# First expert group gathered pair by pair, a weight place used again, and scatters spread over the next pair's steps

## The chip, the cores and the metric

One core of a Trainium2 chip runs the whole program. The metric is the time of one execution on the device in microseconds, as the median of several runs. The profile is of one execution, taken by the hardware profiler; its times count from the span's start.

## What is computed

Two layers over 256 tokens of width 2048. Each layer has a mixer (layer 0: mLSTM and gated linear attention; layer 1: sparse attention), a layer norm, a mixture of experts and a second layer norm. Only the experts matter here:

```python
def moe_ffn(x, router_w, router_bias, w_gate, w_up, w_down):
    aff = jax.nn.sigmoid(jnp.einsum('btd,de->bte', x, router_w))
    ...
    hg = jnp.einsum('btd,edf->btef', x, w_gate)
    hu = jnp.einsum('btd,edf->btef', x, w_up)
    h = (jax.nn.silu(hg) * hu) * comb[..., None]
    return jnp.einsum('btef,efd->btd', h, w_down)
```

There are 16 experts of inner width 512, and each token goes to two experts of one group of four. `comb` holds a token's shares and is zero for all other experts. All weights are float32, so a layer's experts are 201 MB that have to be read once.

## The kernel before

**Rounds, groups, pairs, steps.** The kernel gives each expert room for 64 tokens (`CAP`) a round; these inputs need one round. A round has two groups of eight experts, a group four pairs (`GPAIRS`), a pair twelve steps (`STEPS`). Each step uses one block of weights of 2 MiB that holds a part of both experts of the pair: steps 0 to 7 are the gate and up projections in turn (k in four quarters `m`, `bank` 0 gate and 1 up, `project`, L1124), steps 8 to 11 the down projection. With pairs x = 0 to 7 a layer has 96 steps, and the text counts them from 0 to 95 where it speaks of the stream (step 12 is step 0 of pair 1).

**Places for weights.** A block goes into one of six places in rotation, three in `arena2` and three in `ring` (`step_slot`, L527). The opening pair has two more, in `arena`: step 0 at 0 and step 7 behind it (`OWN_PLACE`, L37). SP issues all loads in order of the steps (`load_step`, L627). Before each it waits on the semaphore `step_used`, which TensorE raises after every step, until the step that had the place is done. While the mixer's last projections run, eight blocks are loaded ahead in an order written out by hand (L688 to L696).

**Tokens.** In the first group the tokens of a pair are gathered as rows: `tokens_as_rows` (L1094) multiplies the pick matrix with the high and low parts of a quarter of the hidden rows, a copy (`rows_kept`) puts the quarter into shared memory, `turn_rows` (L1109) transposes it in four pieces, and a second copy (`turned`) puts it back as columns. Even quarters are copied by ScalarE, odd ones by VectorE, through PSUM banks 6 and 7. The places are columns `i * 128` of two tensors over all pairs: `xc_lo` (k 0 to 7) in `hT`, `xc_hi` (k 8 to 15) in `arena` at 0, that is, where step 0's weights lie. In all later groups `gather_tile` (L1084) gathers k-tiles for the four pairs at once, four tiles ahead of each two steps.

**Results.** The down projection leaves a pair's result in banks 2 to 5. While the next pair runs, ScalarE makes the high part (`rows_hi`, L1655), VectorE the low part (`rows_lo`, L2364), TensorE scatters both to the tokens (`scatter`, L1116), and VectorE adds them into `acc` (`add`, L2368), one quarter of the columns after the other. The first scatter stands ahead of the pair's first step, the second behind its fourth step, the third behind its eighth, the fourth behind the transposes of the hidden rows. `acc`, which starts as the scaled hidden rows, lies where step 7 of the opening pair has its weights; two adds of VectorE and two scalings of ScalarE fill it between pairs 0 and 1 (L1711 to L1715, L2434 to L2441).

**Order.** Each engine runs its instructions in the order in which they are written; `pair` (L1136 for TensorE, L1664 for ScalarE, L2374 for VectorE) is that order written out by hand, and semaphores (`full`, `drained`, `pT_ready`, `h_ready`, ...) link the engines. In the opening pair TensorE gathers two quarters, then transposes the picks, then turns both quarters, and only then runs step 0:

```python
if first and i == 0 and m % 2 == 0:
    for c in range(m, m + 2):
        turn_rows(0, c)
if first:
    pe.wait_ge(s["drained"][m % 2], turned_at(i, 2 * (m // 2) + 1) + 1)
```

## Time and profile before

| | |
|---|---|
| Runs | 1746.27, 1745.79, 1742.66 us |
| Median | 1745.79 us |
| Span of the profiled execution | 1738.9 us |
| Its own time | one of the runs or near them, so 3.8 to 7.4 us above its span |
| TensorE busy (span share) | 1613.1 us (93%) |
| VectorE, ScalarE, GpSimd busy | 734.5, 476.6, 19.2 us |
| DMA | 538 MB, 309 GB/s on average |

The two expert stages are the stretches from about 430 to 900 us and from about 1250 to 1720 us. TensorE is busy nearly all the time in all stages, and the DMA engines are in the expert stages. A busy TensorE is matmuls in flight and not its limit, and an average over stages says little about any of them.

### The profile page before, as it was taken

How to read it: one execution, taken by the hardware profiler on the slowest of the kernel's cores; microseconds unless marked ns; L12 is line 12 of the kernel's file. 1: busy time of each engine (PE TensorE's matmuls, PEld its weight loads, DVE VectorE, ACT ScalarE, POOL GpSimd, SP SyncE). 2: the span in 40 equal slices, each digit the busy share in tenths (PEclk: the TensorE clock that was granted, in tenths of full speed). 3: DMA queues.
4: the chain of work that ended last, by engine and by line, in shares of the span. 5: the costliest groups of instructions: out<-in, count | busy, mean ns of one | idle time of the engine just before them, and what ended most of it. 6: DMA issues, size and time to landing. Idle time of an engine off the chain costs nothing.

```text
span 1738.9 us, 18658 instructions
## 1 busy us (share of the span) xinstructions
PE 1613.1 (93%) x7351; PEld 951.7 (55%) x7351; DVE 734.5 (42%) x1237; ACT 476.6 (27%) x707; POOL 19.2 (1%) x38
## 2 busy tenths in 40 slices
PE   8999999997999999898879999999799999989985
PEld 7888887885433435333238788878543343533322
DVE  6675555656322212111157797656622122111116
ACT  5665445433111101100034345553211010100000
POOL 1000000000000000000000000000000000000000
PEclk9999999998999999999999999999799999999998
DMA  9666554786799999999994565539499999999996
GB/s 274 172 182 182 168 160 140 266 334 238 317 399 421 421 416 422 384 421 421 421 364 141 155 182 159 159 127 387 197 363 412 421 421 416 421 390 422 421 419 243
DMA packets 133542, 538.14 MB, mean 309 GB/s; under 512 B 19392, under 2 KB 20032, under 8 KB 87120
## 3 DMA queue, kind: packets, MB, share of 16 engines
q1 hardware_dynamic: 132880, 532.75, 80.5%
q0 software_dynamic: 576, 4.19, 0.7%
q8 instruction: 59, 0.97, 0.2%
q14 instruction: 27, 0.22, 0.0%
HBM read 534.82 MB, written 2.10 MB: 309 GB/s over the span
## 4 chain that ended last, share of the span: by engine, by line
PE 82%; DMA 8%; DVE 7%; ACT 2%; issue 1%; SPq 0%; DVEq 0%; POOL 0%
PE ps L1132 21%; PE ps L807 12%; PE ps L1212 12%; PE ps L809 12%; PE ps L808 11%; DMA ring<-in_moe_w_up 5%; DMA arena<-in_moe_w_down 2%; PE ps L1121 2%; PE ps L788 2%; PE ps L1122 1%; PE ps L1090 1%; PE ps L1105 1%; PE ps L1113 1%; DVE arena L2372 1%; PE ps L1091 1%
## 5 line engine op out<-in xcount | busy, mean ns | idle before, releaser
L807 PE MATMUL ps<-w_lo,x_hi 128*128 128x512 f32 x880 | 349.7, 397 | 7.4 <-DVE x_lo L2495 1.8
L1921 DVE TENSOR_TENSOR w_lo<-ring,w_hi 128x1024 fp32r<-128x1024 f32 x224 | 270.2, 1222 | 181.4 <-ACT w_hi L1442 179.9
L808 PE MATMUL ps<-w_hi,x_hi 128*128 128x512 f32 x880 | 343.6, 390 | 0.0
L1442 ACT ACTIVATE w_hi<-ring 128x1024 fp32r<-128x1024 f32 x224 | 235.8, 1059 | 306.4 <-PE ps L809 291.5
L2372 DVE TENSOR_TENSOR arena<-ps,arena 128x512 f32<-128x512 f32 x120 | 78.0, 686 | 396.2 <-PE ps L1122 396.2
L807 PEld LDWEIGHTS ps<-w_lo,x_hi 128*128 128x128 f32 x880 | 165.8, 188 | 46.3 <-issue 8.4
L1132 PE MATMUL ps<-ring,arena 128*64 128x512 f32 x768 | 170.1, 594 | 15.9 <-DMA ring<-in_moe_w_up 8.2
L808 PEld LDWEIGHTS ps<-w_hi,x_hi 128*128 128x128 f32 x880 | 166.0, 189 | 33.5 <-issue 0.5
L1212 PE MATMUL ps<-arena 128*64 128x512 f32 x768 | 175.9, 609 | 2.4 <-ACT arena L1701 1.7
L809 PE MATMUL ps<-w_hi,h_lo 128*128 128x512 f32 x384 | 150.5, 392 | 0.0
L1662 ACT ACTIVATE y_hi<-ps 128x512 fp32r<-128x512 f32 x60 | 33.9, 596 | 380.9 <-PE ps L1122 214.6
L1132 PE MATMUL ps<-arena,hT 128*64 128x512 f32 x576 | 129.1, 600 | 2.6 <-DVE hT L2354 1.9
L1132 PEld LDWEIGHTS ps<-ring,arena 128*64 128x64 f32 x768 | 54.3, 137 | 127.5 <-issue 102.5
L1212 PEld LDWEIGHTS ps<-arena 128*64 128x64 f32 x768 | 54.1, 140 | 107.6 <-issue 104.5
L1132 PE MATMUL ps<-ring,hT 128*64 128x512 f32 x448 | 105.4, 625 | 2.4 <-DVE hT L2354 2.4
L809 PE MATMUL ps<-w_hi,x_lo 128*128 128x512 f32 x256 | 99.8, 390 | 0.0
L1132 PEld LDWEIGHTS ps<-arena,hT 128*64 128x64 f32 x576 | 40.9, 138 | 85.4 <-issue 82.5
L809 PEld LDWEIGHTS ps<-w_hi,h_lo 128*128 128x128 f32 x384 | 72.7, 189 | 15.4
L1121 PE MATMUL ps<-y_hi,pick_T 128*128 128x512 f32 x120 | 57.8, 481 | 24.0 <-DVE y_lo L2366 22.6
L1132 PEld LDWEIGHTS ps<-ring,hT 128*64 128x64 f32 x448 | 32.5, 146 | 69.5 <-issue 66.3
L2382 DVE COPY arena<-ps 64x1 f32<-64x1 f32 x32 | 5.0, 156 | 141.9 <-ACT pick_T L1677 141.7
L1132 PE MATMUL ps<-arena 128*64 128x512 f32 x256 | 58.4, 597 | 2.1 <-issue 1.7
(354 smaller groups left out, 1583.7 us busy)
## 6 DMA issues: line engine op xcount, KB each, us to landing
arena<-in_moe_w_down SPq DMA_DIRECT2D x96, 1024.0 KB, 14.6
ring<-in_moe_w_up SPq DMA_DIRECT2D x44, 2048.0 KB, 18.3
arena<-in_moe_w_gate SPq DMA_DIRECT2D x32, 2048.0 KB, 15.4
ring<-in_moe_w_gate SPq DMA_DIRECT2D x32, 2048.0 KB, 16.9
ring<-in_ab_w_in SPq DMA_DIRECT2D x96, 512.0 KB, 3.7
arena<-in_moe_w_up SPq DMA_DIRECT2D x20, 2048.0 KB, 14.4
ring<-in_moe_w_down SPq DMA_DIRECT2D x32, 1024.0 KB, 17.1
ring<-in_c_w_in SPq DMA_DIRECT2D x64, 512.0 KB, 3.6
```

Of the source, the lines that this page charges most:

```text
L788: last = nc.tensor.transpose(t[0:m, n * P:n * P + k], src, ident[0:k, 0:k])
L807: nc.tensor.matmul(t, x_h, w_l[:, k, :], start=(opens and k == 0), stop=False)
L808: nc.tensor.matmul(t, x_h, w_h[:, k, :], start=False, stop=False)
L809: last = nc.tensor.matmul(t, x_l, w_h[:, k, :], start=False, stop=(ends_tiles(lay, n) and k == 1))
L1090: nc.tensor.matmul(t, h_hi[:, tt, mine], pick8[:, tt, :], start=(tt == 0), stop=False)
L1121: nc.tensor.matmul(t, to, y_hi[:, c % 2, :], start=True, stop=False)
L1132: last = nc.tensor.matmul(ps[bank][e * CAP:(e + 1) * CAP, :], xc(k)[:, at:at + CAP], w[:, e, kk, :], start=(k == 0), stop=(k == KT - 1), s ...
L1212: last = nc.tensor.matmul(ps[2 + 2 * half + c][e * CAP:(e + 1) * CAP, :], hT_e[:, j, e * CAP:(e + 1) * CAP], w[:, e, jj, c * BANK:(c + 1) ...
L1442: act.activation(high_unit(n), raw_unit(lay, n)[0], ACT.Copy).then_inc(w_hi_ready, 1)
L1662: act.activation(y_hi[:, c % 2, :], ps[2 + c][:, :], ACT.Copy).then_inc(s["y_hi_ready"], 1)
L1921: v.tensor_tensor(lo, raw, high_unit(n).bitcast(FP32), ALU.subtract).then_inc(w_lo_ready, 1)
L2372: v.tensor_tensor(d, ps[6 + tt][:, :], d, ALU.add).then_inc(s["drained"][tt], 1)
```

## The change

The tokens of the first group lie pair by pair: `xp_lo` (in `hT`) holds pairs 0 and 1, `xp_hi` (in `arena` at 0) pairs 2 and 3. So place A stays free for weights until pair 2's tokens come, and takes steps 0, 8 and 15; place B takes step 7. `OPENING` lists the place of each of the first 24 steps. The first step is an up step (`STEP_BANK`), and it and its followers run after single quarters. The first pick covers only the opening pair's two experts. The next pair's gathers and the elder pair's scatters stand behind single steps. In later groups, eight tiles are gathered ahead of step 0 and the others one step ahead of their use.

```diff
-OWN_PLACE = {0: 0, 7: SLOT}
+OWN_PLACE = {"A": 0, "B": SLOT}
+OPENING = ["A", 2, 3, 4, 5, 0, 1, "B", "A", 2, 3, 4, 5, 0, 1, "A"] + [(n - 2) % 6 for n in range(16, 2 * STEPS)]
+STEP_BANK = (1, 0, 0, 1, 0, 1, 0, 1)
...
+        xp_lo = hT[:, :].rearrange("p (i k j) -> p i k j", i=2, k=KT)
+        xp_hi, _ = carve(arena, 0, [2, KT, P])
...
+        def elder_step(n):
+            return [m for m in range(n) if OPENING[m] == OPENING[n]][-1]
...
                 if not opening(x):
                     sp.wait_ge(M[lay]["step_used"], STEPS * x + st - 5)
-                elif st >= 8:
-                    sp.wait_ge(M[lay]["step_used"], st - 6)
+                elif x > 0 or st >= 8:
+                    sp.wait_ge(M[lay]["step_used"], elder_step(STEPS * x + st) + 1)
...
-                        load_step(lay, 0, 0, (1, 7, 2, 3)[(n - UNITS[lay] + 12) // 3])
-                early, late = (4, 5) if lay == 0 else (5, 4)
+                        load_step(lay, 0, 0, (5, 7, 6, 1)[(n - UNITS[lay] + 12) // 3])
+                early, late = (2, 3) if lay == 0 else (3, 2)
...
-                for st in (0, late, 6, *range(8, STEPS)):
+                for st in (0, late, 4, *range(8, STEPS)):
                     load_step(lay, 0, 0, st)
-                load_pairs(lay, 1, 0)
+                for st in range(STEPS):
+                    load_step(lay, 2, 1, st)
+                load_pairs(lay, 2, 0)
```

TensorE's `pair`, as it is after the change:

```diff
+                    if opens:
+                        tokens_as_rows(0, 0)
+                        pe.wait_ge(s["shares_ready"], 1)
+                    else:
                         pe.wait_ge(s["hT_ready"], x)
...
+                    if opens:
+                        turn_rows(0, 0)
+                    elif i == 0:
+                        for k in range(8):
+                            gather_tile(g, k)
+                    for st in range(8):
+                        if st % 2 == 0 and first:
+                            pe.wait_ge(s["drained"][st // 2 % 2], turned_at(i, 2 * (st // 4) + 1) + 1)
...
+                        if st == 1:
                             pe.wait_ge(s["pT_ready"], x + 1)
                             pe.wait_ge(s["comb_ready"], x + 1)
+                        project(x, i, st, first)
+                        if opens and st < 6:
+                            if st % 2 == 0:
+                                tokens_as_rows(0, st // 2 + 1)
+                            else:
+                                turn_rows(0, st // 2 + 1)
+                        elif not opens and i == 0:
+                            if st == 1:
+                                add_elder(2)
+                            if st in (1, 3):
+                                for k in range(4 * (st // 2) + 8, 4 * (st // 2) + 12):
+                                    gather_tile(g, k)
+                        elif i > 0 and st < 3:
+                            add_elder(st)
+                        elif i > 0 and first and i < GPAIRS - 1 and 3 <= st < 7:
+                            for c in (0, 1) if st < 5 else (2, 3):
+                                if st % 2 == 1:
+                                    tokens_as_rows(i + 1, c)
+                                else:
+                                    turn_rows(i + 1, c)
+                    if opens:
+                        pe.wait_ge(s["rest_picked"], 1)
+                        for c in range(2):
+                            tokens_as_rows(1, c)
+                    else:
+                        add_elder(3)
                     pe.wait_ge(s["h_ready"], x + 1)
...
+                        if opens and st in (8, 10):
+                            for c in (0, 1) if st == 8 else (2, 3):
+                                turn_rows(1, c)
+                        if opens and st == 9:
                             for c in (2, 3):
+                                tokens_as_rows(1, c)
```

ScalarE copies all four quarters of the opening pair, with the high parts of quarters 2 and 3 between; its two scalings of `acc` go:

```diff
-                    if not elder:
+                    if opens:
                         turned(0, 0)
+                        for tt in range(TT):
+                            high(2, tt)
+                        rows_kept(0, 1)
+                        for tt in range(TT):
+                            high(3, tt)
+                        turned(0, 1)
                         for c in (2, 3):
-                            for tt in range(TT):
-                                high(c, tt)
-                        rows_kept(0, 2)
-                        turned(0, 2)
+                            rows_kept(0, c)
+                            turned(0, c)
...
-                    if i == 0:
-                        for tt in range(TT):
-                            act.wait_ge(s["acc_joined"], tt + 1)
-                            act.activation(acc[:, tt, :], acc[:, tt, :], ACT.Copy, scale=ALPHA).then_inc(s["acc_ready"], 1)
```

VectorE picks for two experts first and computes the shares after it; it joins `acc` behind the opening pair's hidden rows and multiplies by ALPHA in pair 1's adds:

```diff
+                pick_half(0, 0, 0, 2)
...
+                pick_half(0, 1, 0, 2).then_inc(s["pick_ready"], 1)
...
+                v.tensor_copy(comb_g[:, :, :], comb_r[:, :, 0:GROUP]).then_inc(s["shares_ready"], 1)
                 norm(1)
                 for tt in range(TT):
                     low(1, tt)
+                pick_half(0, 0, 2, GROUP)
+                pick_half(0, 1, 2, GROUP).then_inc(s["rest_picked"], 1)
...
+                        if joined:
+                            v.scalar_tensor_tensor(d, d, ALPHA, ps[6 + tt][:, :], ALU.mult, ALU.add).then_inc(s["drained"][tt], 1)
```

## Rows read from the trace of the kernel before

**Rows 1.** Windows of the first expert stage, core 0; columns in the first line.

```profile
core 0: us, PE busy (x) PEld busy (x) DVE busy (x) ACT busy (x) POOL busy (x), PEclk, DMA share, GB/s
430.00:442.00 12.00, 12.00 (x52) 6.54 (x54) 8.07 (x14) 2.42 (x5) 0.00 (x0) 0.81 0.00 1
430.00:870.00 440.00, 409.51 (x1816) 166.37 (x1818) 90.75 (x159) 46.55 (x79) 0.00 (x0) 0.97 0.97 400
490.00:500.00 10.00, 10.00 (x42) 3.57 (x42) 2.09 (x4) 0.60 (x1) 0.00 (x0) 0.87 0.89 338
500.00:620.00 120.00, 115.28 (x522) 45.97 (x520) 23.12 (x38) 12.30 (x22) 0.00 (x0) 0.97 1.01 422
620.00:700.00 80.00, 74.75 (x325) 35.88 (x322) 17.35 (x31) 8.43 (x15) 0.00 (x0) 1.00 1.02 419
700.00:740.00 40.00, 34.70 (x152) 13.73 (x153) 6.70 (x12) 3.75 (x7) 0.00 (x0) 0.96 0.94 380
```

**Rows 2.** Timeline of TensorE at each stage's end: start, duration, instruction, idle before.

```profile
873.22 3.65 PE L1132 MATMUL ps<-ring,arena 128*64 128x512 f32 x16 [1.29 <-DMA ring<-in_moe_w_up]
...
1692.40 3.65 PE L1132 MATMUL ps<-ring,arena 128*64 128x512 f32 x16 [1.32 <-DMA ring<-in_moe_w_up]
```

**Rows 3.** Windows of the second expert stage, same columns as rows 1.

```profile
1249.00:1262.50 13.50, 13.50 (x52) 6.68 (x54) 9.63 (x16) 3.50 (x6) 0.00 (x0) 0.70 0.01 1
1249.00:1690.00 441.00, 410.63 (x1820) 166.20 (x1822) 90.55 (x159) 46.55 (x79) 0.00 (x0) 0.97 0.97 400
```

**Rows 4.** Timeline of SP's queue: start, issue time, DMA.

```profile
495.82 0.37 SPq L638 DMA_DIRECT2D ring<-in_moe_w_gate  x1
...
531.25 0.37 SPq L638 DMA_DIRECT2D arena<-in_moe_w_gate  x1
...
1350.51 0.37 SPq L638 DMA_DIRECT2D arena<-in_moe_w_gate  x1
```

**Rows 5.** DMA issues at 495.82, 531.25, 1350.51, 1526.03: size, us to landing.

```profile
ring<-in_moe_w_gate SPq DMA_DIRECT2D x1, 2048.0 KB, 8.7
...
arena<-in_moe_w_gate SPq DMA_DIRECT2D x1, 2048.0 KB, 13.7
...
arena<-in_moe_w_gate SPq DMA_DIRECT2D x1, 2048.0 KB, 15.6
...
ring<-in_moe_w_gate SPq DMA_DIRECT2D x1, 2048.0 KB, 9.5
```

**Rows 6.** Timeline of TensorE in the opening pair.

```profile
434.75 10.52 PE L1132 MATMUL ps<-arena,hT 128*64 128x512 f32 x48
445.20 0.50 PE L1105 MATMUL ps<-h_hi,pick 128*128 128x512 f32 x1
...
447.24 3.65 PE L1132 MATMUL ps<-arena,hT 128*64 128x512 f32 x16
450.82 1.09 PE L1113 MATMUL ps<-ident,arena 128*128 128x128 f32 x8
```

**Rows 7.** Timeline of ScalarE in the opening pair.

```profile
429.08 0.58 ACT L1649 ACTIVATE hT<-ps 128x512 f32<-128x512 f32 x1
...
451.52 0.60 ACT L1653 ACTIVATE arena<-ps 128x512 f32<-128x512 f32 x1 [4.49 <-PE ps L1113]
```

**Rows 8.** Timeline of TensorE at the starts of pairs 1 and 4.

```profile
486.79 0.44 PE L1150 MATMUL ps<-ident,pick 128*128 128x128 f32 x2
...
489.47 0.80 PE L1121 MATMUL ps<-y_hi,pick_T 128*128 128x512 f32 x1 [1.91 <-DVE y_lo L2366]
...
657.99 0.44 PE L1150 MATMUL ps<-ident,pick 128*128 128x128 f32 x2
```

**Rows 9.** First gapless TensorE work in both layers, and the clock's rise.

```profile
429.95 0.80 PE L1105 MATMUL ps<-h_hi,pick 128*128 128x512 f32 x1 [2.03 <-DVE h_lo L2234]
...
1248.74 0.80 PE L1105 MATMUL ps<-h_hi,pick 128*128 128x512 f32 x1 [2.02 <-DVE h_lo L2234]
...
1257.00:1257.50 0.50, 0.50 (x4) 0.17 (x2) 0.47 (x2) 0.47 (x2) 0.00 (x0) 0.86 0.00 0
```

More of the change, by code:

```diff
@@ L564, in scatter_at @@
             if first:
-                return 8 * i + (4 if c == 3 and i < GPAIRS - 1 else c)
+                return 8 * i + (7 if c == 3 and i < GPAIRS - 1 else c)
             return 10 + 4 * (i - 1) + c
@@ L1137, in pair @@
                     x = GPAIRS * g + i
+                    opens = first and i == 0
                     def add_elder(c):
-                        if not (first and i == 0):
-                            scatter(x - 1, (i + 1) % 2, c, group_tiles(g) + scatter_at(first, i, c))
+                        scatter(x - 1, (i + 1) % 2, c, group_tiles(g) + scatter_at(first, i, c))
                     mine = slice(i * P, (i + 1) * P)
-                    if not (first and i == 0):
+                    if opens:
+                        tokens_as_rows(0, 0)
+                        pe.wait_ge(s["shares_ready"], 1)
+                    else:
                         pe.wait_ge(s["hT_ready"], x)
-                    else:
-                        for c in range(2):
-                            tokens_as_rows(0, c)
                     for tt in range(TT):
@@ L1191, in pair @@
                     last.then_inc(s["hT_full"], 1)
-                    if i > 0:
-                        add_elder(3)
-                    if gathers:
-                        for c in range(2):
-                            turn_rows(i + 1, c)
                     pe.wait_ge(s["hT_ready"], x + 1)
-                    if not (first and i == 0):
+                    if not opens:
                         pe.wait_ge(s["y_ready"], 4 * x)
@@ L1665, in pair @@
                     x = GPAIRS * g + i
-                    elder = not (first and i == 0)
-                    added = [group_tiles(g) + scatter_at(first, i, c) + 1 for c in range(2)] if i > 0 else None
-                    if elder and i == 0:
+                    opens = first and i == 0
+                    if not opens and i == 0:
                         rows_hi(x - 1, 2, group_tiles(g) - 1)
                         rows_hi(x - 1, 3, group_tiles(g))
-                    if i > 0:
-                        rows_hi(x - 1, 0)
-                        rows_hi(x - 1, 1)
-                    if not elder:
+                    if opens:
                         rows_kept(0, 0)
@@ L1685, in pair @@
                     elif i == 0:
-                        for k in range(0, 8, 2):
+                        for k in range(0, KT, 2):
                             gathered(g, k)
-                    if i > 0:
-                        rows_hi(x - 1, 2, added[0])
-                    if elder and i == 0:
-                        for k in range(8, KT, 2):
-                            gathered(g, k)
-                    if i > 0:
-                        rows_hi(x - 1, 3, added[1])
+                    else:
+                        rows_hi(x - 1, 0)
+                        rows_hi(x - 1, 1)
+                        for c in range(2, 4):
+                            rows_hi(x - 1, c, group_tiles(g) + scatter_at(first, i, c - 2) + 1)
+                        if first and i < GPAIRS - 1:
+                            for c in (0, 2):
+                                rows_kept(i + 1, c)
+                                turned(i + 1, c)
@@ L2371, in add, with join @@
                         d = acc[:, tt, c * BANK:(c + 1) * BANK]
-                        v.tensor_tensor(d, ps[6 + tt][:, :], d, ALU.add).then_inc(s["drained"][tt], 1)
+                        if joined:
+                            v.scalar_tensor_tensor(d, d, ALPHA, ps[6 + tt][:, :], ALU.mult, ALU.add).then_inc(s["drained"][tt], 1)
+                        else:
+                            v.tensor_tensor(d, ps[6 + tt][:, :], d, ALU.add).then_inc(s["drained"][tt], 1)
+                def join(tt):
+                    return v.tensor_tensor(acc[:, tt, :], h_hi[:, tt, :].bitcast(FP32), h_lo[:, tt, :].bitcast(FP32), ALU.add)
                 def pair(g, i, first):
                     x = GPAIRS * g + i
-                    elder = not (first and i == 0)
-                    at = {c: group_tiles(g) + scatter_at(first, i, c) for c in ((2, 3) if i == 0 else range(4))} if elder else None
-                    if not elder:
-                        rows_kept(0, 1)
+                    opens = first and i == 0
+                    joined = first and i == 1
+                    at = {c: group_tiles(g) + scatter_at(first, i, c) for c in ((2, 3) if i == 0 else range(4))} if not opens else None
                     v.wait_ge(s["pT_ready"], x + 1)
@@ L2383, in pair @@
                     ins.then_inc(s["comb_ready"], 1)
-                    if elder:
-                        for c in ((2, 3) if i == 0 else (0, 1)):
-                            rows_lo(x - 1, c)
-                    if not elder:
-                        turned(0, 1)
+                    if opens:
                         for c in (2, 3):
```

217 lines of the change are left out of this document (93 added, 124 removed).

## The prediction, made before the change was built

> **What bounds the kernel now.** I read the stretches of the first expert stage first, with each engine's busy time and the rate of the transfers. While the stream of expert weights runs undisturbed it moves 422 GB/s, and TensorE is busy in 115 of 120 us [rows 1]. Both look full, so a share of busy time decides nothing. What decides is who waits at the end of the stage, and that is TensorE, for the last weights: it sits idle 1.29 us until a transfer lands at 873.2 us, and 1.32 us at 1692.4 us in the second layer [rows 2]. The four down steps behind it draw on the same stream. So the stage ends when its 96 steps of weights (2 MiB each, steps 0 to 95) have streamed, and only time in which the stream stands still can be won back. At 400 GB/s on average over 440 us instead of 422, the first layer loses 440 x (1 - 400/422) = 22.9 us; the second loses 23.0 [rows 1, 3]. The stretches say where. Nothing moves for 12.0 us from 430 us and for 13.5 us in the second layer: all eight places are full and the first two steps are not done. Rates of 338 GB/s at 490 to 500 us and of 380 at 700 to 740 us lose another 2.0 and 4.0 us; those are places that came free too late [rows 1].
>
> **Prices.** A step's weights land 2.097 MB / 422 GB/s = 4.97 us after the ones before them [rows 1]. Issued when the queue has run dry, a load lands 8.7 us after its issue (step 18, issued at 495.82) [rows 4, 5], so a gap costs whatever issue + 3.7 us lies behind the landing before. Another dry load took 9.5 [rows 5], and less than the bare 4.97 it can't be; those are the ends. A step on TensorE takes (445.20 - 434.75)/3 = 3.48 us; eight gather matmuls take 2.04, so four take 1.02; four turns take 1.09/2 = 0.55 [rows 6]. A turn that a step waits for costs 0.70 (copy starts 0.70 after the turns) + 0.60 (ScalarE's copy) + 0.05 = 1.35 us [rows 6, 7]; the down projection's wait for the copied hidden rows has the same form and gets the same price. Pick transposes and shares take 489.47 - 1.91 - 486.79 = 0.77 us [rows 8]. A scatter is four matmuls of the gather's shape: 1.05 with its hand-over.
>
> **The opening pair.** Loading goes into the same eight places at the same points; only which step takes which place changes, and the steps needed first (0, 3, 4) come last. They land by 430 us, before use: nothing. On VectorE the first pick covers two experts instead of eight, the two low parts come ahead of it, and the shares after it. The sum of what is ahead of the second block's norm is nearly the same, so that norm starts where it did. ScalarE's first copy of rows stands behind the high parts that this norm feeds, so it stays at 429.08 us [rows 7]. That is what is late next: the gathers that now start sooner wait there, and so the earlier pick is worth nothing. From the copy's end at 429.66, four turns at half clock (1.1) and a copy (0.65) put step 0 at 431.4 us, against 434.75 before. The new wait for the shares holds up only the pick transposes, which have until that copy ends. The other picks (and the wait for them) are due 30 us later, ahead of pair 1's gather.
>
> TensorE runs at 1.2 GHz here. Before, it was at 2.4 GHz at most 4.8 us after it began to work without gaps in the first layer (429.95 to 434.75, from where three steps take 10.52) and 8.3 us after in the second (1248.74 to 1257.0) [rows 6, 9]. At half speed those cost 2.4 or 4.15 us; work just ahead of step 0 may take it to 1.5. I take 2.5, the first layer's value and a little, with 1.5 to 4.2 for the range. Step 0 is done at 431.4 + 3.48 + 2.5 = 437.4. Steps 1, 3 and 5 each follow a gather (+4.50), steps 2, 4 and 6 a turn (+4.83), step 7 nothing: 441.9, 446.7, 451.2, 456.0, 460.5, 465.4, 468.8. Then pair 1's gather 2.04, hand-over 1.35 and step 8: 475.7; with pair 1's turns and gather between: 480.3, 485.8, 490.4. TensorE is therefore later at the end of pair 0 than before (486.79 [rows 8]), although it starts sooner: three quarters wait singly for ScalarE.
>
> **Pair 1.** It no longer waits 1.91 us for the elder pair's low part [rows 8]: step 12 runs ahead of the first scatter, and 3.48 us cover the chain of two copies and two subtractions. Steps 12 to 16 end at 494.6, 499.1, 503.7, 508.2 and, after a gather, 513.7; steps 18 and 20 at 523.8 and 534.3.
>
> **The stream.** SP issues in order, each load behind the step that had its place; pair 1's loads are written out ahead of the loop, twelve more waits of the same kind. Step 8 takes place A behind step 0, one step sooner than before: issued 437.4, landed 446.1; 9 to 14 follow without a gap to 475.9. Step 15 (A again) needs step 8: issued 475.7, landed 484.4, a gap of 3.5; steps 16 to 23 stand behind that wait on SP, and none of them would be due sooner. Step 22 needs step 16: issued 513.7, landed 522.4, a gap of 3.2. Step 26 needs step 20: 534.3 + 8.7 = 543.0. Before, step 26 was issued at 531.25 and landed 13.7 later, at 544.95; in the second layer at 1350.51 + 15.6 = 1366.1 [rows 4, 5]. The second layer's opening lies 1248.74 - 429.95 = 818.8 us behind [rows 9], so its step 26 lands at 1361.8. That is 1.95 and 4.3 us sooner.
>
> **After step 26.** Pairs 1 and 2 take 0.77 + 12 x 3.48 + 3.15 + 6.26 + 2.40 = 54.3 us each, under the 59.6 that 12 landings take. Pair 3, without gathers but with two scatters of its own, takes 50.2, so pair 4 starts at about 649.3 us instead of 657.99 [rows 8]. Its first eight gathered tiles now stand ahead of its first step, four tiles later for that release, yet TensorE has gained 8.7 us by then, more than the stream (1.95 to 4.3) and those four tiles (4 x 1.02) together, so I expect no gap at 700 to 740. With none left, step 91 lands 65 x 4.97 = 323.05 us after step 26: 866.05 and 1684.85, against 873.1 and 1692.3 [rows 2]. The tail behind it is unchanged.
>
> **Beside other work.** The two ScalarE scalings of 2048 columns go; the scale goes into eight adds; the two joins (with a wait for all low parts, long there) move behind the first hidden rows, the rounds' bookkeeping behind pair 1. Queued behind the joins are pair 1's copies, due a step and a turn later. All lie beside steps of 3.48 us. Were that cover gone, a scatter would wait for two drains, 2 x 0.60 us. The bank order only swaps which product starts; the gate is complete one step before the end as before. GpSimd has nothing queued here.
>
> **Sum.** 7.05 + 7.45 = 14.5 us. The profiled execution's span is 1738.9 us; the runs shown have a median of 1745.79, 6.9 above, and the execution's own time is not among them by name. Span 1724.4, so 1731.3 us.
>
> The Trainium skill bears on one price: "DMA: Bandwidth & Descriptors", section "Anatomy of one DMA", puts the fixed cost of a transfer at about 2.0 us, fitted on another issue path. The load of step 18 shows 3.7 behind the previous landing and decides here [rows 5]; by the page's value each layer would end 1.7 us sooner and the time be 1727.9, an estimate.
>
> **Rivals.**
> *Only the later gap goes* (0.20). The clock comes up as late as in the second layer, the single hand-overs cost 0.3 us more, a dry load 0.8 more: 3 us a layer. Then step 26 is no sooner in the first layer, and the gain is 4.05 + 4.45 = 8.5: 1737.3.
> *Larger* (0.10). The clock's lower bound (1.0 us less) and dry loads at 7.3, between the two ends of the price (1.4 less): 2.4 us more per layer, 1726.5.
> *The opening swallows it* (0.08). Pairs 0 and 1 take 6 us more than counted, so that step 26 lands 4 us later than before in the first layer; what the later gap returns cancels it: 1743 to 1748.
> *Slower: the clock falls in the quarters' pauses* (0.07). Between turn and step TensorE idles some 0.8 us, three times, and again at the hand-over. If each pause put it back to 1.2 GHz, each would cost 2.4 to 4.15 us, 9.6 to 16.6 a layer. Beyond 7.1 us a layer the stream ends later than before: 2.5 to 9.5 us a layer, 1757.8 in the middle. For it: a stretch with the 1.91 us pause shows 0.87 of the clock. Against: 620 to 700 us holds pauses too and shows 1.00 [rows 1]. The Trainium skill ("TensorE: Matmul & The Clock Gate", section "A second HAM failure mode") says that short idles between groups of matmuls that cycle through PSUM can make the clock swing; no row before shows it for pauses under 1 us.
>
> **Numbers.** Forecast 0.55; 0.2% (3.5 us) is about what a measurement of this kernel can tell from no change. Forecast, first rival and the larger case are faster: 0.85; same 0.08; slower 0.07. The range runs from 1724 (larger case, less the 1.5 us by which runs differ) to 1741 (first rival with clock and hops at their upper bounds); it leaves out the two others.
>
> **What would show it.** Transfers resume at about 438 us, not 442; step 15 and step 22 are issued with the queue nearly dry (about 476 and 514 us); 700 to 740 us runs at 422 GB/s; TensorE waits for weights from about 600 us on; the stage's last up-weights land near 866 us. Wrong if the clock stays at 0.5 past 440 us, if ScalarE's copies in pair 0 come later than 0.7 us behind their turns, or if a gap opens in the second group.

## The result, and the profile after

The changed kernel takes 1737.3 us (median of 20 runs, 1734.04 to 1740.62), the kernel before 1741.7 (20 runs beside it, 1737.19 to 1749.79). The ratio is 0.9976 with a 95% interval of 0.9966 to 0.9985: 4.4 us faster, where 14.5 were predicted. The profiled spans are 1736.1 and 1738.9 us.

The stretches of both expert stages after the change (the windows view; columns as in [rows 1]):

```profile
430.00:442.00 12.00, 11.32 (x40) 3.77 (x40) 8.03 (x12) 3.49 (x7) 0.00 (x0) 0.79 0.40 147
442.00:460.00 18.00, 17.09 (x76) 5.99 (x76) 0.00 (x0) 1.97 (x4) 0.00 (x0) 1.00 1.01 396
...
470.00:490.00 20.00, 19.31 (x95) 8.19 (x93) 7.16 (x6) 2.75 (x5) 0.00 (x0) 1.00 0.87 338
...
500.00:620.00 120.00, 118.63 (x544) 46.33 (x544) 27.43 (x57) 12.68 (x23) 0.00 (x0) 1.00 0.99 407
...
700.00:740.00 40.00, 39.12 (x180) 15.32 (x178) 8.61 (x15) 3.75 (x7) 0.00 (x0) 1.00 1.01 421
430.00:870.00 440.00, 407.55 (x1816) 160.28 (x1818) 88.19 (x155) 43.96 (x80) 0.00 (x0) 0.99 0.98 403
...
1249.00:1690.00 441.00, 408.68 (x1824) 160.99 (x1826) 89.97 (x160) 45.43 (x83) 0.00 (x0) 0.99 0.98 403
```

Against [rows 1, 3] three things are to be seen. The transfers resume inside the first window, and 700 to 740 us runs at 421 GB/s instead of 380: both as predicted. But 500 to 620 us, full at 422 before, now runs at 407, and 470 to 490 at 338. The mean of the stage rises only from 400 to 403. What the opening wins is lost in the 100 us behind it, all of it in the first layer and more than half in the second (table below).

TensorE in the changed kernel, at the end of each stage and once in between (timeline):

```profile
792.53 0.65 PE L1137 MATMUL ps<-arena,hT 128*64 128x512 f32 x2 [1.73 <-DMA arena<-in_moe_w_up]
...
872.15 1.08 PE L1137 MATMUL ps<-ring,arena 128*64 128x512 f32 x4 [1.41 <-DMA ring<-in_moe_w_up]
...
1689.57 0.65 PE L1137 MATMUL ps<-ring,arena 128*64 128x512 f32 x2 [1.32 <-DMA ring<-in_moe_w_up]
```

TensorE still waits for the last weights, as in [rows 2]: the same resource bounds the stage. Step 91 begins at 872.15 instead of 873.22, and at 1689.57 instead of 1692.40.

**A measure that was missing.** A rate of bytes is a mean over sixteen transfer engines, but TensorE waits for the last of them. The trace holds the sixteen semaphore increments of each load. Taken as landed with its last increment, step 91's load lands at 872.11 us, 0.04 ahead of the end of TensorE's wait. The Trainium skill ("DMA: Bandwidth & Descriptors", section "Why a DMA increments its semaphore by 16 and not by 1") says that the engines of one transfer finish independently and that only the full count means that all has landed. The trace agrees: first and last increment of step 60's load lie 4.4 us apart in the change's first layer, and all sixteen of step 15's, issued to a dry queue (one with no load left in it), lie within 0.31 us.

Measured so, the undisturbed stream shows one landing every 4.97 us, so anything above 4.97 between two landings is lost. All kernels of this study, in us, first / second layer ("8" is the landing of step 8's load, "91" that of step 91's, both counted from the first matmul of the layer with the tensor `before`, by which the router finds each token's place: 421.87 and 1240.66 us in the kernel before, called the routing matmul below; a dash: no record of that matmul):

```
kernel                        8             8 to 26        26 to 91          91
predicted                24.2 /  24.2    96.9 /  96.9   323.1 / 323.1   444.2 / 444.2
before                   27.3 /  29.0    95.8 /  96.4   328.2 / 326.3   451.3 / 451.7
after (the change)       22.9 /  22.1   101.7 / 100.9   326.9 / 325.2   451.5 / 448.1
e1 opening only          22.1 /  22.0   100.5 / 101.1   326.1 / 326.7   448.6 / 449.8
e2 later groups only     28.2 /  27.9    96.5 /  98.4   325.0 / 325.1   449.7 / 451.5
e3 late gathers          22.9 /  23.0    97.4 /  97.0   325.2 / 325.9   445.5 / 445.8
e3 again                 23.3 /  22.4    97.1 /  98.0   326.5 / 325.0   446.9 / 445.3
e4 half the matmuls      20.7 /   -      90.7 /  89.6   325.1 / 325.1   436.5 /   -
e5 e3, gathers split     23.6 /  22.0    96.8 /  97.8   326.3 / 325.1   446.7 / 444.8
e6 e3, place A once      27.9 /  27.6    96.4 /  99.0   326.2 / 325.2   450.5 / 451.8
e7 e3, two quarters      24.5 /  25.9    92.0 /  93.5   325.4 / 325.1   441.9 / 444.4
e8 e3, idle filled       23.4 /  20.0    97.3 /  97.4   325.6 / 325.6   446.3 / 443.0
e9 e7, idle filled       23.7 /  22.1    90.6 /  92.4   326.3 / 325.4   440.6 / 439.9
e10 change, two quarters 25.3 /  26.0    96.6 /  97.2   325.0 / 325.0   446.9 / 448.2
```

Eighteen undisturbed landings take 89.5 us. The changed kernel takes 101.7 and 100.9 for them, more than the kernel before; that is where its lead at step 8 went. The losses stand, in the first layer, at steps 9 and 10 (1.76 us), 15 (2.78), 16 to 18 (2.63), 22 and 23 (2.15) and 24 to 26 (3.07).

SP's queue in the changed kernel shows how (timeline; then the issues at 475.49, 494.62, 514.42 and 535.21: size, us to landing):

```profile
475.49 0.37 SPq L642 DMA_DIRECT2D arena<-in_moe_w_up  x1
480.10 0.37 SPq L642 DMA_DIRECT2D arena<-in_moe_w_gate  x1
485.72 0.37 SPq L642 DMA_DIRECT2D ring<-in_moe_w_up  x1
490.33 0.37 SPq L642 DMA_DIRECT2D ring<-in_moe_w_gate  x1
494.62 0.37 SPq L642 DMA_DIRECT2D ring<-in_moe_w_up  x1
...
524.65 0.38 SPq L642 DMA_DIRECT2D ring<-in_moe_w_up  x1
529.26 0.37 SPq L642 DMA_DIRECT2D ring<-in_moe_w_gate  x1
535.21 0.37 SPq L642 DMA_DIRECT2D arena<-in_moe_w_gate  x1
```
```profile
arena<-in_moe_w_up SPq DMA_DIRECT2D x1, 2048.0 KB, 7.3
...
ring<-in_moe_w_up SPq DMA_DIRECT2D x1, 2048.0 KB, 10.7
...
arena<-in_moe_w_down SPq DMA_DIRECT2D x2, 1024.0 KB, 5.8
...
arena<-in_moe_w_gate SPq DMA_DIRECT2D x1, 2048.0 KB, 10.0
```

After the dry gap at 475 us the loads go out one at a time, 4.3 to 6 us apart, at the pace at which TensorE gives places back. That is the stream's own pace, so up to step 26 the queue does not fill again, and most steps that are longer than 4.97 us cost their excess at once.

### The profile page after: what moved, and what is told of

It reads as the page before. It is cut to its first block, busy times and chain, and to the rows that moved or that the text cites. A ratio compares the mean times of both kernels' runs of the same rounds, so it can differ in the third digit from the quotient of the medians.

```text
span 1736.1 us, 18518 instructions
## 1 busy us (share of the span) xinstructions
PE 1607.9 (93%) x7351; PEld 942.0 (54%) x7351; DVE 729.0 (42%) x1233; ACT 472.8 (27%) x711; POOL 19.3 (1%) x38
## 4 chain that ended last, share of the span: by engine, by line
PE 77%; DMA 17%; DVE 4%; ACT 1%; SPq 1%; issue 1%; DVEq 0%
PE ps L1137 19%; PE ps L813 12%; PE ps L815 12%; PE ps L814 12%; PE ps L1219 9%; DMA ring<-in_moe_w_up 6%; DMA ring<-in_moe_w_down 6%; DMA arena<-in_moe_w_down 4%; PE ps L794 2%; PE ps L1125 1%; PE ps L1096 1%; PE ps L1117 1%; PE ps L1109 1%; PE ps L1126 1%; PE ps L1097 1%; PE ps L1110 1%
## 5 line engine op out<-in xcount | busy, mean ns | idle before, releaser
L1219 PE MATMUL ps<-arena 128*64 128x512 f32 x736 | 165.4, 596 | 26.8 <-DMA arena<-in_moe_w_down 14.1
L1137 PE MATMUL ps<-ring,arena 128*64 128x512 f32 x704 | 159.1, 597 | 21.5 <-DMA ring<-in_moe_w_up 14.6
L2427 DVE SCALAR_TENSOR_TENSOR arena<-ps,arena 128x512 f32<-128x512 f32 x16 | 12.0, 750 | 261.8 <-PE ps L1137 261.8
L1137 PE MATMUL ps<-ring,hT 128*64 128x512 f32 x480 | 109.2, 598 | 6.3 <-ACT hT L1662 2.7
L1137 PEld LDWEIGHTS ps<-ring,arena 128*64 128x64 f32 x704 | 47.9, 137 | 122.3 <-issue 85.6
L2385 DVE TENSOR_TENSOR arena<-ps,arena 128x512 f32<-128x512 f32 x104 | 66.9, 685 | 112.3 <-PE ps L1126 112.3
L1137 PEld LDWEIGHTS ps<-arena,hT 128*64 128x64 f32 x544 | 37.3, 140 | 80.0 <-issue 69.1
L1137 PE MATMUL ps<-arena 128*64 128x512 f32 x320 | 72.5, 597 | 5.3 <-DMA arena<-in_moe_w_gate 5.3
L1219 PE MATMUL ps<-ring,arena 128*64 128x512 f32 x288 | 65.5, 596 | 5.3 <-DMA ring<-in_moe_w_down 5.3
## 6 DMA issues: line engine op xcount, KB each, us to landing
arena<-in_moe_w_up SPq DMA_DIRECT2D x20, 2048.0 KB, 14.5
```

The lines of the kernel that those rows point to most:

```text
L1137: last = nc.tensor.matmul(ps[bank][e * CAP:(e + 1) * CAP, :], slots, w[:, e, kk, :], start=(k == 0), stop=(k == KT - 1), skip_group_check= ...
L1219: last = nc.tensor.matmul(ps[2 + 2 * half + c][e * CAP:(e + 1) * CAP, :], hT_e[:, j, e * CAP:(e + 1) * CAP], w[:, e, jj, c * BANK:(c + 1) ...
L2385: v.tensor_tensor(d, ps[6 + tt][:, :], d, ALU.add).then_inc(s["drained"][tt], 1)
```

## The experiments

All were timed beside the kernel before (its medians there: 1741.13, 1741.0 and 1741.32 us). The table's rows are of one profiled execution each; those of e2, e6, e8 and e10 are the slowest of their runs. Copies of other engines and semaphore counts that follow a moved instruction are left out of the diffs.

**e1, the opening alone.** The later groups of the changed kernel in the order of the kernel before.

```diff
-                    elif i == 0:
-                        for k in range(8):
-                            gather_tile(g, k)
+                    elif not first and i > 0:
+                        add_elder(0)
...
                         elif st % 2 == 0 and i == 0:
+                            for k in range(2 * st, 2 * st + 4):
+                                gather_tile(g, k)
...
+                        elif not first and i == 0:
+                            if st in (3, 7):
+                                add_elder({3: 2, 7: 3}[st])
+                        elif not first:
+                            if st in (3, 7):
+                                add_elder({3: 1, 7: 2}[st])
```

> The change's first group (pair by pair, place A used three times) with the later groups ordered as in the kernel before. Theory: the end of a stage is set by the landings of the weights, and in the changed opening the loads of steps 15 to 26 are issued one by one into a queue that is nearly dry, so that step 26 lands no sooner than before; the 6 us that step 8 lands sooner are given back there. Then the opening alone gains nothing: within 2 us of the kernel before (1741.7), step 26's load landing within 2 us of before, and the gap of 1.5 to 5 us at 700 to 740 us is back. Rival: the opening's lead is real and only lost later; then this kernel is 3 us or more faster than before.

1738.79 us, ratio 0.9986 (0.9972 to 1.0000): 2.3 us faster, between what the theory and the rival gave. Step 26's load lands 0.6 and 2.3 us sooner than before (columns 8 and 8 to 26 added), so there the theory holds but for 0.3 us. The theory misses on the second group: the gap does not come back.

**e2, the later groups alone.** The mirror image: the kernel before, with eight tiles ahead of the first step, scatters behind single steps and the up product first.

```diff
+STEP_BANK = (1, 0, 0, 1, 0, 1, 0, 1)
...
+                    if not first and i == 0:
+                        for k in range(8):
+                            gather_tile(g, k)
...
+                        project(x, i, st // 2, st % 2)
+                        if i == 0:
+                            if st == 1:
+                                add_elder(2)
+                            if st in (1, 3):
+                                for k in range(4 * (st // 2) + 8, 4 * (st // 2) + 12):
+                                    gather_tile(g, k)
+                        elif st < 3:
+                            add_elder(st)
```

> The kernel before with only the order of the later groups (eight tiles gathered ahead of the first step, scatters behind single steps) and the order of the two products taken from the change. Theory: the landings of steps 60 to 65 lose 4.7 us in the first layer and 2.9 in the second in the kernel before, and nothing after the change; this part alone brings that back, 5 to 7.6 us faster than before, 1734 to 1737, as fast as the changed kernel or faster. Rival: the gap closes only because the changed opening brings TensorE further ahead; then the gap stays and the gain is under 2 us.

1737.09 us, ratio 0.9977 (0.9961 to 0.9992): 4.0 us, nearly as much as the whole change, but less than the 5 to 7.6 expected. The rate at 700 to 740 us in e1, then in e2 (windows):

```profile
700.00:740.00 40.00, 37.19 (x174) 14.66 (x176) 5.43 (x10) 3.16 (x6) 0.00 (x0) 1.00 1.01 420
```
```profile
700.00:740.00 40.00, 39.14 (x180) 14.57 (x178) 8.46 (x15) 3.76 (x7) 0.00 (x0) 1.00 1.01 422
```

Either part alone closes the second group's gap, so their gains do not add. Why the opening alone does it was not settled: its pair 4 starts 233.2 us after the routing matmul in the first layer, where the kernel before has 236.1.

**e3, pair 2's and 3's gathers at the down steps.** The work is the same; four gathers and four turns leave steps 3 to 6 for the place they have in the opening pair.

```diff
-                        elif i > 0 and first and i < GPAIRS - 1 and 3 <= st < 7:
-                            for c in (0, 1) if st < 5 else (2, 3):
-                                ...
+                    gathers = first and i < GPAIRS - 1
...
+                    if gathers:
+                        for c in range(2):
+                            tokens_as_rows(i + 1, c)
...
-                        if opens and st in (8, 10):
+                        if gathers and st in (8, 10):
                             for c in (0, 1) if st == 8 else (2, 3):
-                                turn_rows(1, c)
+                                turn_rows(i + 1, c)
```

> The changed kernel with the gathers and turns of pairs 2 and 3 moved from behind steps 3 to 6 of the pair ahead to its down steps, so that steps 16 to 20 are done up to 6.3 us sooner; the work is the same. Theory: the places of steps 16 to 20 then come free sooner, the 5 us that the landings of steps 22 to 26 lose in each layer shrink to about 1, and step 91's weights land about 4 us sooner in each layer: 1729 to 1731, 6 to 8 us faster than the changed kernel. Rival: TensorE's total work of pairs 0 and 1 sets it, wherever it stands; then no change, 1736 to 1739.

> The same kernel as e3, beside the three variants of it that follow: 1727 to 1732, and from step 8's landing to step 91's 422 to 424 us in both layers, if the shrunken gaps at steps 22 to 26 are the cause of its gain and not chance; if chance, the stretch goes back to 426 to 429.

1729.31 and 1729.32 us, ratios 0.9927 (0.9903 to 0.9950) and 0.9927 (0.9910 to 0.9944). That is 8 us faster than the change, with nothing removed, and the second run has 423.6 and 423.0 us from step 8's landing to step 91's, as expected. Step 91's load lands 6.0 and 2.3 us sooner in the first run, 4.6 and 2.8 in the second. In the first run the first layer's steps 22 to 26 lose 1.1 us; in the change they lose 5.2. The rival, that total work decides, falls: it matters which place is held up. The window 500 to 620 us of e3, with 419 GB/s where the change has 407:

```profile
500.00:620.00 120.00, 118.01 (x543) 46.58 (x543) 27.43 (x57) 12.88 (x23) 0.00 (x0) 1.00 1.01 419
```

**e4, half of the projections' matmuls.** Two of the four k parts of each gate and up step are left out; all loads stay.

```diff
-                    for kk in range(4):
+                    for kk in (0, 3):
```

> The changed kernel with half of the matmuls of steps 0 to 7 of every pair left out (two of four k parts of gate and up), the loads all as they are. Theory: it is the time at which TensorE gives places back that costs; with steps of half the length the loads follow each other without gaps, from step 8's landing to step 91's takes 413 to 417 us instead of 428.6, and each layer ends 12 to 18 us sooner: 1702 to 1713. Rival: the transfers themselves are slower than 4.97 us a load (unequal transfer engines, a full queue), and TensorE's part is small; then that stretch takes 424 us or more and the time is over 1727.

1709.76 us (two runs), ratio 0.9816 (0.9779 to 0.9853). From step 8's landing to step 26's it takes 90.7 and 89.6 us, the undisturbed 89.5. So the transfers do not limit the opening; TensorE's releases do, with about 11 us a layer. From 26 to 91 even this kernel, whose releases come sooner, takes 325.1, not 323.1. The four down loads of pair 3, which bring half rows, land 5.1 us apart, which makes 0.55 of these 2 us; one landing in each layer that came 1.3 us late makes most of the rest (last section).

**e5, pair 1's second half gathered later.** In e3 the gather and turns of pair 1's quarters 2 and 3 move from behind steps 9 and 10 to behind steps 12 and 14.

```diff
+                        elif first and i == 1 and st < 5:
+                            if st in (0, 2):
+                                for c in (2, 3):
+                                    (tokens_as_rows if st == 0 else turn_rows)(1, c)
+                            else:
+                                add_elder({1: 0, 3: 1, 4: 2}[st])
```

> e3 with the gathers and turns of pair 1's second half moved from behind steps 9 and 10 to behind steps 12 and 14, so that steps 10 and 11 are done 1 to 3 us sooner and step 12 stands as before. Theory: the landings of steps 15 to 19 lose 4 to 5 us because their places come free at TensorE's pace; those of 17 and 18 come back, 1 to 2 us a layer, 1725 to 1728. Rival: step 19's load waits for step 12, which is no sooner, so the wait only moves there: within 1.5 us of e3.

1730.14 us, ratio 0.9928 (0.9910 to 0.9945): no gain. In the first layer steps 15 to 17 lose 1.5 us instead of the 5.9 of e3's second run, but steps 14 and 23 lose 2.8 instead of nothing. The rival's time came, though the loss moved to steps 14 and 23 and not to 19 (0.39): from step 8's landing to step 26's it takes 96.8 us in the first layer where e3's runs have 97.4 and 97.1. The wait was only moved.

**e6, place A used once.** In e3, steps 8 to 23 take the six places in rotation, as before; the eight blocks loaded ahead are issued in the order of the kernel before too.

```diff
-OPENING = ["A", 2, 3, 4, 5, 0, 1, "B", "A", 2, 3, 4, 5, 0, 1, "A"] + [(n - 2) % 6 for n in range(16, 2 * STEPS)]
+OPENING = ["A", 0, 1, 2, 3, 4, 5, "B"] + [(n - 2) % 6 for n in range(8, 2 * STEPS)]
```

> e3 without the second and third use of place A: steps 8 to 23 take the six places in rotation as in the kernel before, so that step 8's load waits for step 1 instead of 0 and step 15's for step 9 instead of 8. Theory: each load of the opening is released one step later, load 8 lands 4 to 5 us later and the queue is dry as long again, 3 to 6 us a layer, 1735 to 1741. Rival: TensorE's pace sets the opening and one place more only moves the same wait; then under 2 us slower than e3.

1740.27 us, ratio 0.9993 (0.9981 to 1.0005): 11 us slower than e3. Step 8's load lands 5.0 and 4.6 us later, and nothing gives that back, as the theory had it. The added place is worth more than the whole change shows.

**e7, two quarters at a time.** In e3, the opening pair is run as in the kernel before: two gathers, picks, two turns, then step 0; ScalarE's copies in the same order.

```diff
                         tokens_as_rows(0, 0)
+                        tokens_as_rows(0, 1)
                         pe.wait_ge(s["shares_ready"], 1)
...
-                        if opens and st < 6:
-                            if st % 2 == 0:
-                                tokens_as_rows(0, st // 2 + 1)
-                            else:
-                                turn_rows(0, st // 2 + 1)
+                        if opens and st in (2, 3):
+                            for c in (2, 3):
+                                if st == 2:
+                                    tokens_as_rows(0, c)
+                                else:
+                                    turn_rows(0, c)
```

> e3 with the opening pair run by two quarters at a time as in the kernel before: both quarters are gathered and turned ahead of step 0, the other two behind steps 2 and 3. Theory: step 0 starts 3 to 4.5 us later and step 8's load lands as much later, but the steps behind it follow faster and the 1.7 us that loads 9 and 10 lose go; 1.5 to 3 us a layer, 1732 to 1735. Rival: the single hand-overs between ScalarE and TensorE cost as much as the early start brings; then within 1.5 us of e3.

1724.72 us, ratio 0.9896 (0.9877 to 0.9916): 4.6 us faster than e3, against both theories, which gave it as slower or equal. TensorE in the changed kernel, then in e7 (timelines):

```profile
430.22 6.02 PE L1137 MATMUL ps<-arena,hT 128*64 128x512 f32 x16 [0.69 <-ACT hT L1662]
436.17 0.50 PE L1109 MATMUL ps<-h_hi,pick 128*128 128x512 f32 x1
...
437.30 3.65 PE L1137 MATMUL ps<-arena,hT 128*64 128x512 f32 x16
440.88 0.66 PE L1117 MATMUL ps<-ident,hT 128*128 128x128 f32 x4
442.23 3.65 PE L1137 MATMUL ps<-ring,hT 128*64 128x512 f32 x16 [0.69 <-ACT hT L1662]
```
```profile
432.26 1.60 PE L1117 MATMUL ps<-ident,hT 128*128 128x128 f32 x8
434.05 7.09 PE L1137 MATMUL ps<-arena,hT 128*64 128x512 f32 x32 [0.18 <-ACT hT L1661]
```

By single quarters the first step starts early and takes 6.02 us; then each second step has a turn and 0.69 us of idle time ahead of it. By two quarters step 0 starts later, but two steps take 7.09 us together, and the hand-over costs 0.18. Pair 1 begins at 487.05 in e7 and at 490.22 in the change. The early start is overtaken. In the second layer of this execution the same two steps of e7 take 9.09 us, as the clock was still at 1.2 GHz when they began, and pair 1 begins only 0.8 us sooner than in the change (68.0 and 68.8 us after the routing matmul).

**e8 and e9, the idle time filled.** Matmuls that nobody reads, into a free bank: four ahead of the first turn in e3, seven ahead of the second gather in e7.

```diff
+                        for _ in range(4):
+                            nc.tensor.matmul(ps[2][:, :], pick8[:, 0, 0:P], h_hi[:, 0, 0:BANK], start=True, stop=True)
                         turn_rows(0, 0)
```

> e3 (opening pair by single quarters) with four matmuls that nobody reads put into TensorE's idle time ahead of the first turn, on a bank that is free then. In e3 the first step runs at 1.2 GHz and takes 6.4 us where a step takes 3.58; by two quarters (e7) it starts 3 us later, but at 2.4 GHz. Theory: that half of the clock is what makes the early first step worth little; with the idle time filled the clock rises sooner, step 0 takes 4 to 5 us, and the time falls by 2 to 5 us, to 1724 to 1727. Rival: the three single hand-overs between ScalarE and TensorE (0.69 us of idle and a turn each) are the cost, the clock is not; then within 1.5 us of e3's 1729.3.

> e7 (two quarters at a time) with seven such matmuls in the 3 us in which TensorE waits for the second block's low part. Theory: the second gather, the picks and the turns then run at 2.4 GHz, step 0 starts 1 to 2 us sooner and is not slower: 1720.5 to 1723.5. Rival: the clock does not rise sooner, or the matmuls delay the second gather: 1724 to 1727.

e8: 1724.74 us, ratio 0.9904 (0.9888 to 0.9920). e9: 1719.28 us, ratio 0.9872 (0.9851 to 0.9892). TensorE's first steps, e8 in both layers, then e9 with its filling (timelines), and e9's first window:

```profile
431.11 6.33 PE L1137 MATMUL ps<-arena,hT 128*64 128x512 f32 x16 [0.69 <-ACT hT L1660]
...
1247.26 3.65 PE L1137 MATMUL ps<-arena,hT 128*64 128x512 f32 x16 [0.69 <-ACT hT L1660]
```
```profile
426.63 3.14 PE L1152 MATMUL ps<-h_hi,pick 128*128 128x512 f32 x7
429.85 0.50 PE L1109 MATMUL ps<-h_hi,pick 128*128 128x512 f32 x1
...
432.78 7.09 PE L1137 MATMUL ps<-arena,hT 128*64 128x512 f32 x32 [0.25 <-ACT hT L1663]
```
```profile
430.00:442.00 12.00, 11.75 (x62) 5.29 (x64) 9.32 (x16) 4.55 (x8) 0.00 (x0) 1.00 0.38 130
```

In e8 the clock was at 2.4 GHz when step 0 began in the second layer, and still at 1.2 in the first; the second layer's step 91 lands 2.4 to 2.8 us sooner than in e3's two runs, the first layer's between theirs. So half of the clock costs some 2.5 us a layer, and four filling matmuls do not always avert it: the profiled execution took 1729.4 us, where e8's other four took 1724.2 to 1725.3. In e9 the granted clock of 430 to 442 us is 1.00 (0.79 in the change), and step 91 lands 3.1 us sooner than in e8's second layer, where step 0 ran at the full clock too: about that much is what single quarters cost by their hand-overs. So the theory of e8 holds, its rival's "the clock is not" falls, and the hand-overs cost about as much again. e9 is 1.2 us faster than its theory's range. The Trainium skill ("TensorE: Matmul & The Clock Gate", section "Why this matters for your kernels") advises against idle gaps between bursts of matmuls. The trace agrees that such a gap costs: with the 3.05 us ahead of e7's second gather filled, TensorE is at 2.4 GHz from 429.6 us on in e9, 7.8 us after the routing matmul, and in e7 12.2 us after it. In both it was at 1.2 GHz before, so a fall of the clock in the gap is not what these rows show.

**e10, the change with two quarters.** The edit of e7, made to the changed kernel itself.

> The changed kernel itself, with only the opening pair run by two quarters at a time as before; pair 2's gathers stay behind steps 15 to 18. Theory: TensorE is 4 us further ahead at the end of pair 0, as e7 was against e3, and every later release of the opening is sooner by that: 4 to 5 us faster than the changed kernel, 1732 to 1734. Rival: the gathers behind steps 15 to 18 make steps 16 to 20 late anyway; then under 2 us faster, 1735.5 to 1738.

1732.52 us, ratio 0.9942 (0.9925 to 0.9959), 4.8 us faster than the change. The price of single quarters is the same by the medians with the gathers at either place. The profiled executions show it in the first layer alone (step 91 at 446.9 and 451.5 us, in the second at 448.2 and 448.1).

## Why the prediction was right in part

**Right.** That the last weights' landing sets the stage's end. Step 0 was given for 431.4 us; the opening began 1.29 us sooner in this execution, so its 430.22 stands for 431.5, and the 2.5 us for half of the clock measured 2.44 (1.6 in the second layer, where step 0 took 5.21). A wait for a copy after a turn cost 0.69 us of idle time, as priced. The *slower* rival falls: the granted clock is 1.00 from 442 us on, and from 1254 us on in the second layer, through all pauses of 0.69 us.

**Right, but not for the reason given: no gap at 700 to 740 us.** The prediction counted on TensorE's lead, 8.7 us by the start of pair 4 at 649.3 us. There is none in the first layer. TensorE in the changed kernel at a down step of pair 3, and at the start of pair 4 (timeline):

```profile
646.71 3.65 PE L1219 MATMUL ps<-arena 128*64 128x512 f32 x16 [1.44 <-DMA arena<-in_moe_w_down]
...
656.66 0.44 PE L1155 MATMUL ps<-ident,pick 128*128 128x128 f32 x2
```

TensorE waits for pair 3's weights, and pair 4 starts 236.1 us after the routing matmul, as in the kernel before (in the second layer 233.6, before 236.5). In e2 pair 4 starts at 239.1 and 237.1, later than before, and the gap closes all the same. So the order of the later groups closes it by itself, whose eight tiles ahead of the first step the prediction counted as a cost; which part of that order does it, no run tells.

**The step that failed: "9 to 14 follow without a gap", then one gap of 3.5 us at step 15 and one of 3.2 at step 22.** The sum let a dry queue cost once, and counted it as full again behind each dry load. From step 8 to 26 it gave 96.9 us; 101.7 and 100.9 were measured. The loss was spread over eleven of these eighteen loads in the first layer and nine in the second, since releases came at the stream's own pace (4.97 us a load by [rows 1]; steps with their gathers and scatters took 4.3 to 6). e4 shows it from one side (no loss with short steps), e3 and e7 from the other. This is 4.8 and 4.0 us. Step 26's load shows both halves of it in the first layer: it was issued 2.2 us later than counted (535.21, which stands for 536.5, against 534.3), and took 10.0 us to land where a dry queue was priced at 8.7.

**The price of a step, 3.48 us.** It was read as a third of three steps in a row [rows 6]. A step that stands alone takes 3.58 (437.30 to 440.88; 447.24 to 450.82 in [rows 6] shows it too). Over twenty steps that makes step 20 about 2 us late, part of the 4.8.

**The price of a dry load, 8.7 us.** The row that it was read from was no dry load: step 18's was issued at 495.82, and step 17's landed 2.4 us later, at 498.22. (Nor was the one of 9.5: the load ahead of it landed 4.5 us after its issue.) Step 8's took 7.2 and step 15's 7.3, so load 8 landed 1.3 and 2.1 us sooner than predicted. Here the Trainium skill's figure was nearer than the row that I chose: 7.3 is 2.3 above the 4.97 of a streaming load, where "DMA: Bandwidth & Descriptors", section "Anatomy of one DMA", gives about 2.0 and the row 3.7.

**"65 x 4.97 = 323.05" after step 26.** It took 326.9 and 325.2, 3.8 and 2.1 us more. The sum gave every landing 4.97 us. The half rows of pair 3 take 0.55 of the excess in each layer, as in e4. Single landings that came late take 3.1 and 1.6, the topic of the last section.

The terms close: -1.3 + 4.8 + 3.8 = 7.3 us too late in the first layer, -2.1 + 4.0 + 2.1 = 4.0 in the second; 14.5 less 11.3 leaves 3.2 us for the two stages of the profiled execution, where the spans differ by 2.8 and the medians by 4.4.

**The rivals.** The time is the one that *Only the later gap goes* gave, 1737.3, but by luck and not by its mechanism: the clock was not later, the hand-overs not dearer and the dry loads cheaper than counted. The prediction started from 1745.79 us, the median of three runs, and twenty runs have 1741.7; later executions took 1.8 us more than their spans, by which the one profiled before took about 1740.7, an estimate. Reckoned from there, the rival's gain of 8.5 us would give 1733.2 and the forecast's 14.5 would give 1727.2. That the time lies in the predicted range is the same luck. The opening's 4.4 and 6.9 us at step 8 had become 1.6 us too late and 2.4 sooner at step 26. Of the second group's gap, 4.7 and 2.9 us came back, and landings late in another way (last section) took 3.1 and 1.6 of them.

**What no rival had.** Two parts of the change work against its aim: single quarters (4.6 to 4.8 us by e7 and e10), and the gathers of pairs 2 and 3 behind steps 3 to 6 of the pair ahead (8 us by e3). I priced each in its own place, and did not ask whether another order with the same work would release the places sooner. e9 keeps place A, drops both and fills the idle time: 22 us faster than before, 18 faster than the change.

## What to carry to other kernels

When a stream of loads runs dry, write its recurrence load by load: each load leaves when its place comes free, and a queue that is refilled at the stream's own pace stays nearly empty. Put work that nobody waits for yet behind the steps whose places are not needed next, and count a part's worth by another order of the same work. An early start at half of the clock, with a hand-over at each step, can be overtaken by a later one without them.

## What the runs showed of the hardware

**Late landings come with the loading of code.** With a full queue, single landings still came 0.3 to 1.7 us late, as at steps 29 (1.56) and 75 (1.53) of the change's first layer; the second is TensorE's wait of 1.73 us at 792.53 above. Each had a packet of 16,384 bytes of the instruction queue shortly ahead of it (at 556.0 and 789.9 us, 1.09 and 1.07 us long). In the traces of the change and of all experiments, 55 landings between steps 27 and 91 came more than 0.3 us late, and 54 of them had such a packet between 4 us ahead of the landing before and their own; of all landings 0.24 to 0.33 have. Most packets do no harm: 54 of the 258 in these stretches have a late landing with them, and the kernel before has 22 packets and no late landing outside its gap at steps 60 to 65. The Trainium skill ("Runtime: NRT & Kernel Launch", section "Instruction fetch mechanics") says that code is fetched in blocks of 16 KiB by a queue of its own, and that this is mostly hidden. The size agrees, and most packets cost nothing here either. That a packet holds up one of the sixteen transfer engines, and that TensorE's wait for the last of them makes this cost visible, is argued from the coincidence; no run took the packets away.

**Transfer engines drift apart.** Step 15's load, into a dry queue, had 0.31 us between its first and last increment; at step 79 it was 6.0. The distance grows in jumps, with the late landings: from 2.8 to 4.3 us at step 29 and from 4.4 to 6.0 at step 75. In all of the 55 but one (e2's step 58) the first increment came within 0.3 us of its time, and only later ones were late. So some of the engines fall behind while others do not, and the distance stays. A gap in the bytes would then cost less than its length while the slowest engine still has work, and bytes moved behind a gap could be the fast ones running ahead; this is argued, and no run tests it.
